# The last attention unit of a hybrid decoder layer in its own order, with gate and row loads reordered

**Trace summary.** One profiled execution on the slowest core, in us unless ns is written; L12 is line 12 of the kernel. 1 busy time (PEld: TensorE's weight loads), 2 busy tenths in 40 slices (PEclk: granted clock), 3 DMA queues, 4 the chain that ended last, 5 costly groups with the idle time before them and its releaser, 6 DMA issues.

```text
span 693.7 us, 11426 instructions; the slowest of 8 cores (688.9 to 693.7 us)
## 1 busy us (share of the span) xinstructions
PE 665.4 (96%) x4504; PEld 629.3 (91%) x4504; DVE 503.6 (73%) x714; ACT 392.9 (57%) x608; POOL 105.3 (15%) x104
## 2 busy tenths in 40 slices
PE   4999989999999999999999999999998999999995
PEld 3989989999999999999999999999997877788884
DVE  4868766666766775676667567665858899999884
ACT  5664634554455555445545555464556786877772
POOL 2220061015004101500420141023011010000000
PEclk9999999999999999999999999999999999999998
DMA  8833123103401410230141023113359999999991
GB/s 254 263 128 102 32 74 110 32 1 88 156 1 38 146 32 1 82 115 18 31 153 32 1 83 102 32 32 92 119 184 320 288 286 316 328 312 312 325 322 43
DMA packets 41269, 93.38 MB, mean 135 GB/s; under 512 B 4720, under 2 KB 18032, under 8 KB 39680
## 3 DMA queue, kind: packets, MB, share of 16 engines
q1 hardware_dynamic: 41216, 92.65, 42.3%
HBM read 87.85 MB, written 0.52 MB: 127 GB/s over the span
## 4 chain that ended last, share of the span: by engine, by line
PE 65%; issue 19%; DVE 5%; DMA 4%; SPq 2%; POOL 1%; ACT 1%; POOLq 0%; ACTq 0%; DVEq 0%
PE banks L573 8%; PE banks L572 8%; PE banks L574 8%; PE banks L551 7%; PE banks L552 7%; PE banks L553 7%; PE banks L630 3%; PE banks L653 2%; DMA w_raw<-in_w_units 2%; PE banks L611 2%; PE banks L612 2%; DMA rope<-rope 2%; DVE w_lo L1007 1%; SPq L415 1%; PE banks L648 1%
## 5 line engine op out<-in xcount | busy, mean ns | idle before, releaser
L572 PE MATMUL banks<-w_lo,hn_hi 128*128 128x256 f32 (+1 forms) x520 | 147.6, 284 | 0.0
L573 PE MATMUL banks<-w_hi,hn_lo 128*128 128x256 f32 (+1 forms) x520 | 147.0, 283 | 0.0
L574 PE MATMUL banks<-w_hi,hn_hi 128*128 128x256 f32 (+1 forms) x520 | 146.9, 283 | 0.0
L551 PE MATMUL banks<-hn_hi,w_lo 128*128 128x344 f32 (+1 forms) x384 | 126.0, 328 | 0.1
L552 PE MATMUL banks<-hn_lo,w_hi 128*128 128x344 f32 (+1 forms) x384 | 124.3, 324 | 0.0
L553 PE MATMUL banks<-hn_hi,w_hi 128*128 128x344 f32 (+1 forms) x384 | 123.9, 323 | 0.0
L574 PEld LDWEIGHTS banks<-w_hi,hn_hi 128*128 128x128 f32 (+1 forms) x520 | 97.6, 188 | 0.5
L572 PEld LDWEIGHTS banks<-w_lo,hn_hi 128*128 128x128 f32 (+1 forms) x520 | 97.3, 187 | 0.5
L573 PEld LDWEIGHTS banks<-w_hi,hn_lo 128*128 128x128 f32 (+1 forms) x520 | 97.3, 187 | 0.5
L1007 DVE TENSOR_TENSOR w_lo<-w_raw,w_hi 128x1024 fp32r<-128x1024 f32 x56 | 71.3, 1276 | 8.0 <-ACT w_hi L706 7.5
L1337 POOL TENSOR_TENSOR att<-att 128x1039 f32<-128x1039 f32 x16 | 33.2, 2078 | 268.2 <-DVE att L1097 268.2
(11 more groups left out here) (238 smaller groups left out, 1450.7 us busy)
## 6 DMA issues: line engine op xcount, KB each, us to landing
hn_raw<-in_w_rows SPq DMA_DIRECT2D x31, 1024.0 KB, 12.0
w_raw<-in_w_units SPq DMA_DIRECT2D x58, 512.0 KB, 4.5
f_raw<-in_w_rows SPq DMA_DIRECT2D x10, 1024.0 KB, 12.6
att<-in_x SPq DMA_DIRECT2D x6, 512.0 KB, 11.3
rope<-rope SPq DMA_DIRECT2D x64, 43.0 KB, 1.9
first_raw<-in_w_rows SPq DMA_DIRECT2D x2, 1024.0 KB, 7.3
rope<-in_w_units SPq DMA_DIRECT2D x3, 512.0 KB, 6.5
mask<-in_w_units SPq DMA_DIRECT2D x3, 512.0 KB, 6.6
```

What stands on the lines that cost most here:

```text
L551: pe.matmul(out, lo(slot, k, P), x_hi, start=(k == 0), stop=False)
L572: pe.matmul(out, x_hi, lo(slot, k % 4, 2 * P), start=(k == 0), stop=False)
L573: pe.matmul(out, x_lo, hi(slot, k % 4, 2 * P), start=False, stop=False)
L574: mm = pe.matmul(out, x_hi, hi(slot, k % 4, 2 * P), start=False, stop=(k == KT - 1))
```

**Old kernel.**

| | us |
|---|---|
| median of 3 runs | 707.29 |
| lowest and highest | 696.41, 712.27 |
| the profiled execution, its own time | 695.69 |
| span of the profiled core (1) | 693.7 |
| spans of the cores | 688.9 to 693.7 |
| TensorE busy | 665.4 (96%) |
| VectorE busy | 503.6 (73%) |
| ScalarE busy | 392.9 (57%) |
| GpSimd busy | 105.3 (15%) |
| DMA, mean rate over the span | 127 GB/s read from HBM |

**Task.**

```python
h = concat([meta, x])                       # 16 + 1024 rows, D = 1024
proj = rmsnorm(h, norm_mix_g) @ w_in        # qa ka va qb kb vb ga gb, 1024 columns each
# branch a, 8 heads: two softmaxes of a pair (2 x 64), head dim of values 128
p = softmax(where(causal, qa @ ka.T / 8, -inf));  oa = (p[0] - lam * p[1]) @ va
# branch b ("strict"), 16 heads of 64:
z = qb @ kb.T / 8
log_1m = where(strict, log_sigmoid(-z), 0);  excl = reverse_exclusive_cumsum(log_1m)
ob = where(strict, exp(log_sigmoid(z) + excl), 0) @ vb
oa = rmsnorm(oa, subln_g) * (1 - lam_init)
merged = sigmoid(ga) * (oa @ w_out_a) + sigmoid(gb) * (ob @ w_out_b)
h = h + merged @ w_out
h = h + square(relu(rmsnorm(h, norm_mlp_g) @ w_up)) @ w_down
out = rmsnorm(h, norm_final_g)[16:]
```

**Modification.** Unit 7 gets a table of its own. Its scores A1, B0 and B1 stand behind products (7,1), (8,1) and (9,1) (before: (8,1), (10,1), (12,1)); the turns of A, of B0, and two value sums of A and two of B0 stand behind products (10,1) to (15,1), and the gate stage keeps one value sum of A, one of B0, and all turns and sums of B1. ScalarE's and VectorE's lists follow, with both scans of unit 7 and both `take` products (those now on VectorE, not GpSimd) in the unit's own stage. The strict sums of unit 7 use bank 6 of the score banks. The loads of gate slots 5 and 6 are issued ahead of the row slots; row slots 2 to 5 follow gate 4 together, and 6 and 7 stand between later gate loads.

```diff
@@ -70,7 +70,6 @@
 
 WIDE = 4 * BANK
 HN_GATES, HN_HIGH = 7, 8
-EARLY_ROWS = ((2, 3), (4, 5), (6, 7))
 RAW2, RING2 = 8, 4
 
 HEADS = ("A0", "A1", "B0", "B1")
@@ -80,11 +79,10 @@
 TURN_BUF = {"A": 0, "B0": 2, "B1": 1}
 
 GATE_ITEMS = {
-    0: [("values", "A", 2), ("turn", "B0", 0)], 2: [("values", "B0", 0), ("turn", "B0", 1)], 4: [("values", "B0", 1), ("turn", "B0", 2)],
-    6: [("values", "B0", 2)], 7: [("turn", "B1", 0)], 9: [("values", "B1", 0), ("turn", "B1", 1)],
-    11: [("values", "B1", 1), ("turn", "B1", 2)], 13: [("values", "B1", 2)],
+    0: [("values", "A", 2), ("turn", "B1", 0)], 2: [("values", "B0", 2), ("turn", "B1", 1)], 4: [("values", "B1", 0), ("turn", "B1", 2)],
+    6: [("values", "B1", 1)], 8: [("values", "B1", 2)],
 }
-LAST_VALUES = 13
+LAST_VALUES, LAST_B_BANK = 8, 6
 
 
 FIRST_PRODUCTS = [P_V, P_V + 1, P_V + 2, P_KA, P_KB, P_V + 3, P_KA + 1, P_KB + 1, P_KA + 2, P_Q, P_KB + 2, *range(P_V + 4, PRODUCTS)]
@@ -136,8 +134,28 @@
 }
 
 
+PE_LAST = {
+    (0, 1): [("turn", "w", "B0", 0), ("values", "w", "A", 2)],
+    (1, 1): [("values", "w", "B0", 0), ("turn", "w", "B0", 1)],
+    (2, 1): [("turn", "u", "q", 0)],
+    (3, 1): [("turn", "w", "B0", 2), ("values", "w", "B0", 1)],
+    (4, 1): [("turn", "w", "B1", 0), ("values", "w", "B0", 2)],
+    (5, 1): [("turn", "w", "B1", 1), ("values", "w", "B1", 0)],
+    (6, 1): [("turn", "w", "B1", 2), ("values", "w", "B1", 1), ("scores", "u", "A0", 0)],
+    (7, 1): [("values", "w", "B1", 2), ("scores", "u", "A1", 0)],
+    (8, 1): [("scores", "u", "B0", 0)],
+    (9, 1): [("scores", "u", "B1", 0)],
+    (10, 1): [("turn", "u", "A", 0)],
+    (11, 1): [("turn", "u", "A", 1), ("values", "u", "A", 0)],
+    (12, 1): [("turn", "u", "B0", 0)],
+    (13, 1): [("values", "u", "A", 1), ("turn", "u", "B0", 1)],
+    (14, 1): [("values", "u", "B0", 0), ("turn", "u", "A", 2)],
+    (15, 1): [("values", "u", "B0", 1), ("turn", "u", "B0", 2)],
+}
+
+
 def pe_table(u):
-    return {0: PE_FIRST, 1: PE_SECOND}.get(u, PE_LATER)
+    return {0: PE_FIRST, 1: PE_SECOND, UNITS - 1: PE_LAST}.get(u, PE_LATER)
 
 
 def pe_items():
@@ -369,6 +387,10 @@
 
         return ps[:, O_BANK, 0:2 * P].rearrange("p (h x c) -> p h x c", h=2, x=2)[:, :, x, :]
 
+    def b_sums(u):
+
+        return ps[:, LAST_B_BANK if u == UNITS - 1 else O_BANK, 2 * P:4 * P].rearrange("p (x c) -> p x c", x=2)
+
     def fold_place(h):
 
         return junk[:, (2 * h) * P:(2 * h + 1) * P], junk[0:HD, (2 * h + 1) * P:(2 * h + 2) * P]
@@ -395,6 +417,12 @@
         engine.wait_ge(q_step, 3 * u + 3)
         engine.tensor_tensor(q_twice[:, 0:2, 1, :], q_twice[:, 0:2, 0, :], q_sin, ALU.add)
         engine.tensor_tensor(q_twice[:, 0:2, 0, :], q_twice[:, 0:2, 0, :], q_sin, ALU.add).then_inc(q_roped, 1)
+
+    def take(engine, u, head):
+
+        z, rest = SCORE_BUF[head], REST_BUF[head]
+        engine.wait_ge(scanned, 2 * u + (1 if head == "B0" else 2))
+        engine.tensor_tensor(att[:, z, 0:L - 1], att[:, z, 0:L - 1], att[:, rest, 1:L], ALU.mult).then_inc(taken, 1)
 
     @block.sync
     def _(sp):
@@ -468,20 +496,24 @@
                 sp.wait_ge(v_done, KEY_TILES * (UNITS - 1) + (5 if n < 6 else 7))
             sp.dma_start(rows.place(n), rows.weights(n, a)).then_inc(rows.sem(n), 16)
         
-        load_w(FIRST_GATE + 3)
+        def load_gates(first, last):
+            for n in range(FIRST_GATE + first, FIRST_GATE + last + 1):
+                load_w(n)
+
+        load_gates(3, 3)
+        load_gates(5, 6)
         sp.wait_ge(scored, 3 * (len(HEADS) * (UNITS - 1) + 2))
         load_row_slot(0)
-        for n in EARLY_ROWS[0]:
-            load_row_slot(n)
-        load_w(FIRST_GATE + 4)
         sp.wait_ge(scored, 3 * len(HEADS) * UNITS)
         load_row_slot(1)
-        for n in EARLY_ROWS[1]:
+        load_gates(4, 4)
+        for n in range(2, 6):
             load_row_slot(n)
-        for n in range(FIRST_GATE + 5, N_SLOTS):
-            load_w(n)
-        for n in EARLY_ROWS[2]:
-            load_row_slot(n)
+        load_gates(7, 7)
+        load_row_slot(6)
+        load_gates(8, 9)
+        load_row_slot(7)
+        load_gates(10, GATE_PRODUCTS * GATE_SLOTS - 1)
 
     @block.tensor
     def _(pe):
@@ -639,6 +671,8 @@
             if what == "A" and g == 0:
                 if u:
                     pe.wait_ge(o_summed, u)
+            if what == "B0" and g == 0 and u == UNITS - 1:
+                pe.wait_ge(masked, 3 * len(HEADS) * UNITS)
             if what != "A" and g == 0 and (u or what == "B1"):
                 pe.wait_ge(b_folded, 2 * u + int(what[1]))
             for x in range(TILE_GROUP):
@@ -648,7 +682,7 @@
                     pe.matmul(out, at[:, ring, 1, q], val, start=(t == 0), stop=False)
                     mm = pe.matmul(out, at[:, ring, 0, q], val, start=False, stop=(t == KEY_TILES - 1))
                 else:
-                    out = ps[:, O_BANK, 2 * P:4 * P].rearrange("p (x c) -> p x c", x=2)
+                    out = b_sums(u)
                     val = v[:, t, 2 + int(what[1]), :, :].rearrange("p x c -> p (x c)")
                     mm = pe.matmul(out, val, at[:, ring, :, q], start=(t == 0), stop=(t == KEY_TILES - 1))
             mm.then_inc(valued, 1)
@@ -800,7 +834,10 @@
 
         def out_part(u):
 
-            act.wait_ge(b_folded, 2 * u + 2)
+            if u < UNITS - 1:
+                act.wait_ge(b_folded, 2 * u + 2)
+            else:
+                act.wait_ge(valued, VALUE_NO[u, "A", GROUPS - 1] + 1)
             act.wait_ge(q_roped, min(u + 2, UNITS))
             if u:
                 act.wait_ge(o_summed, u)
@@ -812,8 +849,6 @@
             values_high(u, 4)
             values_high(u, 5)
             sigmoids(u, "B0")
-            if u == UNITS - 1:
-                rows_high(0)
             values_high(u, 6)
             turned_high(u, "A", 0)
             values_high(u, 7)
@@ -953,6 +988,28 @@
             out_part(w)
             shift_b(w, 1)
             values_high(u, 0)
+            if u == UNITS - 1:
+                exp(u, 0)
+                values_high(u, 1)
+                exp(u, 1)
+                sigmoids(u, "B0")
+                values_high(u, 2)
+                sigmoids(u, "B1")
+                values_high(u, 3)
+                out_square(w)
+                turned_high(u, "A", 0)
+                values_high(u, 4)
+                turned_high(u, "A", 1)
+                rows_high(0)
+                values_high(u, 5)
+                turned_high(u, "B0", 0)
+                values_high(u, 6)
+                turned_high(u, "B0", 1)
+                values_high(u, 7)
+                turned_high(u, "A", 2)
+                values_high(u, 8)
+                turned_high(u, "B0", 2)
+                break
             values_high(u, 1)
             exp(u, 0)
             values_high(u, 2)
@@ -961,7 +1018,6 @@
             values_phase(u)
 
         w, first = UNITS - 1, FIRST_GATE
-        turned_high(w, "A", 2)
         split(first + 2)
         split(first + 3)
         for n in range(N_SLOTS - FIRST_GATE):
@@ -969,20 +1025,20 @@
                 if kind == "turn":
                     turned_high(w, what, group)
             split(first + n + RING)
-            if n == 5:
+            if n == 1:
+                out_part(w)
+            if n == 3:
+                out_square(w)
                 ob_high(0)
-            if n == 8:
+            if n == 4:
                 shift_b(w, 0)
-            if n == 10:
-                rows_high(1)
-            if n == LAST_VALUES:
-                out_part(w)
             if n == LAST_VALUES + 1:
                 shift_b(w, 1)
+                rows_high(1)
+            if n == LAST_VALUES + 3:
                 ob_high(1)
             if n % GATE_SLOTS == GATE_SLOTS - 1:
                 open_gates(n // GATE_SLOTS)
-        out_square(w)
 
     @block.vector
     def _(dve):
@@ -1082,6 +1138,8 @@
         def mix(u):
 
             dve.wait_ge(exped, 2 * u + 2)
+            if u:
+                dve.wait_ge(o_summed, u)
             dve.reciprocal(z_inv[:, :], z_sum[:, :]).then_inc(z_inverted, 1)
             dve.wait_ge(z_inverted, u + 1)
             dve.tensor_scalar(z_coef[:, :], z_inv[:, 1:2], z_sum[:, 0:1], neg_lam[:, 0:1], ALU.mult, ALU.mult).then_inc(z_coefed, 1)
@@ -1108,7 +1166,7 @@
             if u:
                 dve.wait_ge(b_shifted, 2 * (u - 1) + h + 1)
                 dve.wait_ge(b_summed, 2 * (u - 1) + h + 1)
-            dve.tensor_reduce(whole, ps[:, O_BANK, 2 * P:4 * P].rearrange("p (x c) -> p c x", x=2), AXX, ALU.add).then_inc(b_folded, 1)
+            dve.tensor_reduce(whole, b_sums(u).rearrange("p x c -> p c x"), AXX, ALU.add).then_inc(b_folded, 1)
 
         def rows_low(n):
             dve.wait_ge(rows.hi_done, n + 1)
@@ -1142,8 +1200,6 @@
             turned_low(u, "A", 0)
             values_low(u, 7)
             turned_low(u, "A", 1)
-            if u == UNITS - 1:
-                rows_low(0)
             values_low(u, 8)
 
```

(70 more changed lines are left out.)

**Estimate beforehand.** TensorE was taken to bound the kernel where the change acts; 3.8 us won minus 1.5 us lost, with perhaps 0.5 us from loads and as much back from the norm, left about 2.5 of 707.3 us: 704.5 us, range 692 to 710.

**Outcome.** New time over old: 1.0325, so slower.

In the first timing the changed kernel took 722.14 us against 701.45 us for the kernel before: ratio 1.0325, 95% interval 1.0262 to 1.0388. That is slower, and above the top of the range, 710 us. In a later timing the same changed kernel took 707.48 us against 696.44 us, ratio 1.0157 (1.0138 to 1.0176). The difference between the two ratios is a lower clock of TensorE in the finish stage, which some cores had in every execution of the first timing and none in the later one; both numbers need this to be read. The medians take all executions, and the ratios only those in which neither die was held up more than the other, so a ratio is not the quotient of its medians.

A forecast was written before the change was run, and what follows sets the result against it.

The forecast's parts named there:

- 3.8 us won by loading two gate slots early: Gate stage: loading gate slots 5 and 6 at about 492 us removes a 2.2 us wait and probably a 1.6 us clock dip.
- 1.5 us lost in the last unit's stage: Last unit: VectorE has B0's first turn copy ready near 519 us, TensorE asks near 517 us; 1.5 us lost.
- 0 to 2 us lost by row loads between gate loads: Gate loads: row slots 6 and 7, now between them, may give back 0 to 2 us; the sum took perhaps 0.5.
- an earlier last norm: Last norm: coming earlier, it gives back as much as the perhaps 0.5 us from the loads.
- The forecast's way to a slower kernel, 711 us: Last unit: one chain, three turn waits of some 2 us, clock dips, later gate loads; 711 us; over 2% slower 0.03.

**Why the prediction was wrong.**

The forecast was 704.5 us, slightly faster than 707.3 us, on this sum: 3.8 us won by loading two gate slots early, 1.5 us lost in the last unit's stage, and 0 to 2 us lost by row loads between gate loads, of which the sum took 0.5 us and set it off against as much from an earlier last norm. (These terms leave 2.3 us, 705.0 us, and not 704.5; the slip is small beside the miss.) The kernel came out slower: by 1.0157 in a timing with the clock undisturbed, and by 1.0325 in the first timing. The 707.48 us of the undisturbed timing lie inside the range of 692 to 710 us, but by luck: the kernel before took 696.44 us there, and the change made it 11 us slower where 2.8 us faster was forecast.

A gate slot is 0.5 MB of gate weights, worth six matmuls; a row slot is 1 MB of weights for the finish stage. Both are split into a high part by ScalarE and a low part by VectorE before TensorE takes them.

**The main cause of the loss on every core is what was put between the gate slots.** Two row loads of 1 MB now stand between the gate loads, and the split of row slot 1 between the last gate splits. TensorE waited 9.2 us for gate weights between 541 and 563 us, and the finish stage began 74.6 us behind the last unit's first scores in place of 62.7 us (medians of the eight cores). With both put behind the gates again, and all else of the change kept, the kernel took 696.71 us against 696.44 us before, ratio 1.0001, while the full change took 707.48 us beside it.

**"Row loads between gate loads may give back 0 to 2 us" was the mis-sized term.** Where the row split already stood behind the gates, taking the row loads away too brought the kernel from 703.21 to 696.71 us, 6.5 us; put into the kernel before by themselves they cost 9 us (1.013). The prediction left out that nine gate slots (7 to 15) were still to be loaded when gate 7 could leave at 528.37 us. Nine times 0.5 MB and two times 1 MB make 6.8 MB, 22 us at the 315 GB/s that the DMA reached where it was full (311 to 323 in the windows); without the rows it is 4.7 MB and 15 us. So by this estimate the last gate load is in at about 543 us without the rows and 550 us with them, at the earliest, and TensorE, at 1.4 us for a gate slot, has caught up with the queue by gate 8. The traces bear the difference out: the last gate load was issued 20.0 us behind that of gate 7 (548.41 against 528.37 us), and 13.1 us behind it with the rows moved away (543.24 against 530.15 us). Gate 10, with both rows ahead of it, landed some 13.8 us after its issue. The Trainium skill, in DMA: Bandwidth & Descriptors, section Queues, rings and completion order, says that transfers issued by the sync engine go through one row of rings and that each DMA engine takes its descriptors in ring order. By that rule a later issue queues behind a larger one; the trace agrees: the late landings of gates 8 and 10 (538.73 and 546.07 us) are those with a row load just ahead.

**The split of row slot 1 was missing from the prediction.** The diff moves its high part between the high parts of gates 13 and 14, and its low part before the low part of gate 15. These passes take 1.91 and 2.29 us, more than TensorE has slack behind 1.4 us of matmuls. TensorE waited 2.90 us and 1.63 us for gates 14 and 15 while the DMA was nearly idle (share 0.13). Moving this split alone behind the gates gained 4.3 us (707.48 to 703.21 us).

The row loads and the row split act nearly independently. The row loads cost 6.5 us without the split between the gates, and about 6 us with it (ratio 1.0157 with both, 1.0068 with the split alone; these two are from different chips). The split cost 4.3 us with the row loads and about 4.7 us without them (1.0068 to 1.0001). Together they make the 11 us of the change.

**A part of this price is a lower clock behind the waits.** The forecast's way to a slower kernel, 711 us, had TensorE wait some 2 us at three turns of the last unit and its clock dip behind each wait. Those waits did not come. The dips did, in the gate stage: behind waits of 3.63 and 2.90 us the granted clock fell to 0.50, and the profiled core ran 14 gate matmuls at 0.63 us in place of 0.39, some 3 us (an estimate, 0.2 us each by their distances). With the row loads and the row split behind the gates no core had such a matmul. The runs do not separate this from the waits, since both went together.

**The 1.5 us lost in the unit's stage was put at the wrong wait and was too small.** The forecast had TensorE wait for the first turn copy of a strict head; it waited 0.2 us for one turn copy. It waited 1.2 us at the scores for the mask passes that free the score banks, and 0.8 us at a value sum of A for a value tile that stood behind a row split of 2.28 us on VectorE: 2.2 us in all. (A wait of 0.5 us for the fold of a strict head came later, in the gate stage.) The last unit's scores now come faster than VectorE empties their banks. Counted from these scores the gates began after 36.4 us in place of 31.2 us, on every core. Of these 5.2 us some 1.5 us is work moved out of the gate stage, three turns of 0.24 us and two value sums of 0.36 us. That leaves 3.7 us lost: the 2.2 us of waits, and 1.5 us in delays too short for the list of waits, which was not traced further.

**The 3.8 us won by early gates 5 and 6 was about half right.** Alone in the kernel before, that edit gave 0.9969 (0.9952 to 0.9986), 2.2 us. The half-clock stretch went, but 1.7 us of the 2.2 us wait stayed, since the scan and two splits stood on VectorE before the copy that TensorE waited for. In the changed kernel that scan is out of the way and this wait is gone. With the row loads and the row split undone the gate stage took 27.1 us in place of 31.5 (medians of the cores), 4.4 us less: 1.5 us of moved work and 2.9 us won. This and the 3.7 us lost in the unit's stage nearly cancel: the ratio was 1.0001 (0.9989 to 1.0012).

**The rest of the first timing's ratio is the clock, and its cause stays open.** In the first timing the slow cores ran the finish stage at a granted clock of 0.81 and spaced their 512-column matmuls 0.26 us apart where they took 0.23 us just before. From 600 to 640 us that made 160 matmuls in place of 177. Cores 0 and 1 fell to 0.81 between 570 and 571 us and cores 4 and 5 at about 572 us, and they stayed there to the end, and so ended some 15 us later than the other four. Every execution of the first timing had at least one pair at a mean of 0.95, and one had all eight cores there. The kernel before took 696 to 697 us in five of its ten executions of that timing and 706 to 750 us in the other five, whose clocks are not on record, so it was probably not free of this either. My first theory, that the waits bring this on, did not hold. The same kernel with 9.3 us of waits had no core below 0.98 in four executions of a later timing. The kernel before with only the two gate loads moved early, with 1.7 us of waits in its trace, had one pair at 0.95 in three of eight executions, and the changed kernel with the row loads and the row split put back, with 0.4 us of waits for gate weights, had two cores at 0.93 in one of ten. So the waits are neither enough nor needed; whether the chip, its load or heat, or the denser finish decides was not settled.

**What to carry to other kernels.**

When a queue feeds the engine that bounds the kernel at nearly its own pace (here 0.5 MB in 1.7 us of loading against 1.4 us of matmuls per slot), whatever is put between its items can cost its full length, in the DMA queue and in ScalarE's and VectorE's lists alike (here two loads of 3.3 us by the DMA's rate cost 6.5 us, and split passes of 1.91 and 2.29 us cost 4.3 us); add up all bytes from the first free buffer to the last item before saying that a load hides. A diff that reorders several lists is to be read list by list, for every operation that changed its place relative to the ones on the path: here one split moved by a few steps cost 4 us. A wait can cost more than its length, when the clock falls behind it. And a ratio from one timing can hold a clock that another timing does not show, so look at the cores' granted clocks before explaining all of it.

**What the runs showed of the hardware.**

Beside the two levels of TensorE's clock, 1.2 GHz (0.50) and 2.4 GHz (1.00), the rows show a steady 0.81 that lasted from about 572 us to the end, on pairs of neighbouring cores (0 and 1, 4 and 5), while the other pair of the same die ran at 1.00 from 580 to 690 us. Matmuls of 512 columns went from 0.23 to 0.26 us apart, in TensorE's list of core 5 (start us, us, operation):

```profile
571.55 0.39 PE L1618 MATMUL banks<-f_hi,ob 128*128 128x512 f32 x1
571.78 0.39 PE L1619 MATMUL banks<-f_hi,ob 128*128 128x512 f32 x1
...
573.05 0.43 PE L1618 MATMUL banks<-f_hi,ob 128*128 128x512 f32 x1
573.31 0.43 PE L1619 MATMUL banks<-f_hi,ob 128*128 128x512 f32 x1
```

The Trainium skill, in TensorE: Matmul & The Clock Gate, Part 1, has a peak-current limiter that takes a whole die to 13/16 of the clock, 1.95 GHz, once a third core of that die runs dense matmuls, and that holds while the load lasts. The level agrees with the trace (13/16 is 0.81), and so does that it lasted to the end of the matmuls. The extent differs: in this execution half of each die was held, and the kernel before ran the same matmuls on all eight cores at means of 0.990 to 0.996 in its profiled execution. The measurement decides.
